# Four blocks of each down projection multiplied as plain 32-bit numbers

## The chip, the cores and the metric

The kernel runs on one core of a Trainium2 chip. The metric is the device time of one execution in microseconds (us). The median of the runs of the kernel before is 572.6 us (three runs, 572.45 to 572.87).

## The reference, cut to what matters

The program is a decoder trunk of two layers over 256 tokens of width 1024, in float32. Each layer has an attention sub-layer with two groups of heads and a feed-forward sub-layer. The change touches the last product of the second:

```
D_MODEL, SEQ, DEPTH, D_FF = 1024, 256, 2, 2816

def hybrid_layer(x, ...):
    h = rms_norm(x, g_attn_pre)
    proj = einsum('bsd,de->bse', h, w_in) + b_in
    ...                                       # attention of both head groups
    x = x + rms_norm(einsum('bse,ed->bsd', mix, w_out), g_attn_post)
    h = rms_norm(x, g_ffn_pre)
    f = silu(einsum('bsd,df->bsf', h, w_gate)) * einsum('bsd,df->bsf', h, w_up)
    x = x + rms_norm(einsum('bsf,fd->bsd', f, w_down), g_ffn_post)
    return x
```

## The kernel before, in words

The 256 tokens are two tiles (T = 2) of 128. All weights of a layer are cut into 46 blocks of 128 x 2048 numbers (1 MB each), in the order in which TensorE (PE) uses them: blocks 0 to 8 are the input projection, 9 to 12 the output projection, 13 to 34 the gate and up projections in six chunks of 512 columns, and 35 to 45 the down projection. A down block has two row tiles of 128 of the 2816 inner columns and all 1024 output columns. Blocks are numbered from 0 in each layer.

Every large product is made from rounded numbers. A number is split into a high part, the number rounded to the type `fp32r`, and a low part, what is left of it, rounded too. A product is the sum of three matmuls: high by high, high by low and low by high. For the weights ScalarE (ACT) writes the high part from the landed block (`hi`, line 550) and VectorE (DVE) subtracts it to get the low part (`lo`, line 803). The activations of the feed-forward sub-layer are transposed in 32 x 32 pieces by DVE and GpSimd (POOL, `exchange`), and then `hi_f` (line 585, ACT) and `lo_f` (line 1007, DVE) make the two parts of them.

SyncE (SP) loads the blocks in order into three places, `raw`. The parts lie in four places, `w_h` and `w_l`. Block b lies in place b mod 3 (and mod 4) as long as b is below `SKIP_AT` = 38; from 38 on it is (b - 46) mod 3 (and mod 4), so that the next layer's block 0 follows on without a seam. `before(b, RAW)` is the block that lay in b's raw place ahead of it. A load (`load_block`, line 352) waits until `lo` of that block is done, since the raw numbers are then no longer read. SP issues its loads one after the other, so a load that waits holds back those behind it. ACT's `hi` waits for the landing and until PE has used the block that lay in the same place of `w_h` and `w_l`. PE (`multiply`, line 1164) waits for `lo_ready` of a block and multiplies it with both token tiles; with its last matmul of a block it raises `block_used`.

In the down projection PE takes blocks 35 to 41 for token tile 0 and then 1, block by block, and blocks 42 to 45 first all for tile 0 and then all for tile 1. Ahead of block 35 it waits for the parts of the first four chunks of activations and ahead of block 42 for those of all (`f_landed`).

The order of the work on each engine is written out by hand in the code, and semaphores connect the engines.

Of the kernel before, what the change touches and what calls it, by code (L numbers as in the profile page):

```python
# [25 lines left out]
P = 128  # L26
# [29 lines left out]
BLOCKS += [("both", k, 4, LAST * BANK, BANK) for k in (0, 4)]  # L56
FIRST_DOWN = len(BLOCKS)
KF = FF // P
KF_OWN = 20
BLOCKS += [("down", k, 2, 0, D) for k in range(0, KF, 2)]  # L60
NB = len(BLOCKS)
PROJ_COLS = [(4 * GROUP, 256), (3 * GROUP, BANK), (GROUP, BANK), (0, BANK), (2 * GROUP, BANK)]


# [9 lines left out]
def slot(b, slots=SLOTS):  # L74
    return b % slots if b < SKIP_AT else (b - NB) % slots
# [89 lines left out]
def trunk(nc, x_in, b_in, g_attn_pre, g_attn_post, g_moba, g_swa, sinks_in,  # L165
# [3 lines left out]
    with ExitStack() as ctx:  # L169
# [6 lines left out]

        x = sb("x", [P, T, D])
        actT = {s: sb("actT_" + s, [P, D // P, SEQ], F32R) for s in "hl"}
        fT = {s: sb("fT_" + s, [P, KF_OWN, SEQ], F32R) for s in "hl"}
        raw = sb("raw", [P, RAW, BLOCK])  # L180
        w = {s: sb("w_" + s, [P, SLOTS, BLOCK], F32R) for s in "hl"}
        bias = sb("bias", [P, 2, BANK])
# [96 lines left out]

        HELD = [Order(names) for names in HOLDS]  # L280
        RAW_IN = [Order([b for b in range(NB) if slot(b, RAW) == n]) for n in range(RAW)]
        USED = Order([b for b in range(NB) if not completes(b, T - 1)])
        tiles = [(ph, t) for ph in range(2) for t in range(T)]
        X_READY, ROWS, SQ_X, R_X, R_Y = (Order(tiles) for _ in range(5))
# [6 lines left out]
        def turned(L, key):  # L291
# [7 lines left out]
        HIT = Order([("ht", 0, 0, 0), ("ht", 0, 0, 1), ("ht", 0, 1, 0), ("ht", 0, 1, 1), ("mix", SWA, 0),  # L299
                     ("mix", SWA, 1), ("mix", MOBA, 0), ("mix", MOBA, 1), ("ht", 1, 0, 0), ("ht", 1, 0, 1),  # L300
                     ("ht", 1, 1, 0), ("ht", 1, 1, 1)])
        F_PARTS = Order([(c, t) for c in range(FFN_CHUNKS) for t in range(T)])

        def transposed(name):

            if name[0] == "ht":
                return actT, 4 * name[3], 4, name[2]
            if name[0] == "mix":
                return actT, 4 * name[1], 4, name[2]
            if 4 * name[1] < KF_OWN:  # L310
                return fT, 4 * name[1], 4, name[2]
            return actT, 4 * name[1] - KF_OWN, KF - 4 * name[1], name[2]

        def f_blocks(c):

# [9 lines left out]

        def f_part(s, c, t):

            dst, k, nk, _ = transposed(("ft", c, t))
            return dst[s][:, k:k + nk, tokens(t)].rearrange("p k (i b) -> p k i b", b=32)

# [14 lines left out]
        @block.sync  # L345
        def _(sp):
            def place_free(sem, count):

                sp.wait_ge(sem, count)
                sp.sem_inc(places_free, 1)  # L350

            def load_block(L, b, wait=True):
                r = slot(b, RAW)
                if wait:
                    place_free(lo_ready, L * NB + before(b, RAW) + 1)
                sp.dma_start(raw[:, r, :], w_blocks[L, b]).then_inc(raw_in[r], 16)

            def load_bias(L, ci):
                col, n = PROJ_COLS[ci]
                sp.dma_start(bias[:, ci % 2, 0:n], broadcast(b_in[L, col:col + n], n)).then_inc(bias_in[ci % 2], 16)  # L360

            def load_sinks(L):
                sp.dma_start(sinks[:].rearrange("p j i -> p (j i)"), broadcast(sinks_in[L], HEADS)
                             ).then_inc(sinks_loaded, 16)

            def projected(L, ci, t):

                name = ("proj", ci, t)
                place_free(drained[BANK_OF[name]], HELD[BANK_OF[name]].done(L, name) + 1)

            def load_part(b, p):

                cols = early_cols(b, p)
                sp.dma_start(raw[:, b, cols], w_blocks[0, b, :, cols]).then_inc(part_in.get((b, p), raw_in[b]), 16)

            sp.dma_start(xT_row[0], xT_first_in).then_inc(xT_in_done[0], 16)
            for p in range(4):
                load_part(0, p)
            sp.dma_start(xT_row[1], xT_second_in).then_inc(xT_in_done[1], 16)
            load_part(1, 0)  # L380
            load_part(1, 1)
            load_block(0, 2, wait=False)
            load_bias(0, 0)
            sp.dma_start(cos[:], cos_in.rearrange("(t p) n -> p t n", p=P)).then_inc(tables_in, 16)
            sp.dma_start(sin[:], sin_in.rearrange("(t p) n -> p t n", p=P)).then_inc(tables_in, 16)
            sp.dma_start(x[:, 0, :], x_in[0, 0:P, :]).then_inc(x_in_done[0], 16)
            load_block(0, 3)
            sp.dma_start(x[:, 1, :], x_in[0, P:SEQ, :]).then_inc(x_in_done[1], 16)
            load_sinks(0)
            load_bias(0, 1)  # L390

            for L in range(depth):
                for b in range(RAW + 1, NB):
                    load_block(L, b)
                    if b == 6:
                        place_free(rows_ready, ROWS.done(L, (0, 1)))
                        sp.dma_start(gain_a[:, 0:GROUP], broadcast(g_moba[L], GROUP)).then_inc(gain_a_in, 16)
                        sp.dma_start(gain_a[:, GROUP:D], broadcast(g_swa[L], GROUP)).then_inc(gain_a_in, 16)

                        sp.dma_start(gain_b[:], broadcast(g_attn_post[L], D)).then_inc(gain_b_in, 16)  # L400
                    if b == 7:
                        projected(L, 0, 1)
                        load_bias(L, 2)
                    if b == 9:
                        projected(L, 1, 1)
                        load_bias(L, 3)
                    if b == 11:
                        projected(L, 2, 1)
                        load_bias(L, 4)
                    if b == 15:  # L410
                        projected(L, 4, 1)
                        sp.dma_start(gain_ffn, broadcast(g_ffn_pre[L], D)).then_inc(gain_ffn_in, 16)
                    if b == 24:
                        place_free(x_ready, X_READY.done(L, (0, 1)))
                        sp.dma_start(gain_b[:], broadcast(g_ffn_post[L], D)).then_inc(gain_b_in, 16)
                if L < depth - 1:


                    following = L + 1
                    place_free(rows_ready, ROWS.done(L, (1, 1)))  # L420
                    sp.dma_start(gain_a[:], broadcast(g_attn_pre[following], D)).then_inc(gain_a_in, 16)
                    load_bias(following, 0)
                    load_bias(following, 1)
                    load_sinks(following)
                    for b in range(RAW + 1):
                        load_block(following, b)
            sp.wait_ge(x_ready, X_READY.done(depth - 1, (1, 0)))
            sp.dma_start(out[0, tokens(0), :], x[:, 0, :]).then_inc(out_done, 16)
            for c in range(2):
                sp.wait_ge(half_ready, c + 1)  # L430
                cols = slice(c * BANK, (c + 1) * BANK)
                sp.dma_start(out[0, tokens(1), cols], x[:, 1, cols]).then_inc(out_done, 16)
            sp.wait_ge(out_done, 16 * 3)
# [3 lines left out]
        def _(pool):  # L437
# [62 lines left out]
            def exchange(L, c, t):  # L500

                pool.wait_ge(squares_ready[t], f_count(L, c))
                if L or c:
                    pool.wait_ge(f_lo_ready, F_PARTS.before(L, (c, t)) - 1)
                n = 32 * f_blocks(c)
                for i in range(4):
                    for j in range(4):
# [29 lines left out]
        def _(act):  # L537
            def hi(L, b, wait=True):

                r = slot(b, RAW)  # L540
                act.wait_ge(raw_in[r], RAW_IN[r].done(L, b) * 16)
                last = before(b)
# [247 lines left out]
        def _(dve):  # L790
# [8 lines left out]

            def lo(L, b):  # L800

                dve.wait_ge(hi_ready, L * NB + b + 1)
                nc.vector.tensor_tensor(w["l"][:, slot(b), :], raw[:, slot(b, RAW), :],  # L803
                                        w["h"][:, slot(b), :].bitcast(F32), ALU.subtract).then_inc(lo_ready, 1)

# [197 lines left out]

            def lo_f(L, c, t):

                dve.wait_ge(f_hi_ready, F_PARTS.done(L, (c, t)))
                nc.vector.tensor_tensor(f_part("l", c, t), f_view(c, t), f_part("h", c, t).bitcast(F32), ALU.subtract
                                        ).then_inc(f_lo_ready, 1)
# [142 lines left out]
        def _(pe):  # L1151
# [12 lines left out]
            def multiply(L, t, b, halves=(0, 1)):  # L1164
# [10 lines left out]
                else:  # L1175
                    names = [(m, col // BANK, t)]
                if halves[0] == 0:
                    if t == 0:
                        pe.wait_ge(lo_ready, L * NB + b + 1)
                    if first:  # L1180
                        for name in names:
                            claim(L, name)
                left, at = (fT, k0) if m == "down" else (actT, k0)
                if m == "down" and k0 >= KF_OWN:
                    left, at = actT, k0 - KF_OWN
                n = min(n, BANK)
                right = {s: w[s][:, slot(b), :].rearrange("p (k n) -> p k n", k=nk) for s in "hl"}
                steps = [(k, s, r, name) for k in range(halves[0] * nk // 2, (halves[-1] + 1) * nk // 2)
# [110 lines left out]

            def f_landed(L, c):  # L1300

                pe.wait_ge(f_lo_ready, F_PARTS.done(L, (c, T - 1)))

            def rows_landed(L, ph, t):
                for half in range(2):
# [179 lines left out]
```

## Time and profile before

| | |
|---|---|
| median of the runs | 572.6 us |
| the profiled execution | 572.25 us, span 570.3 us |
| PE busy | 562.4 us, 99% of the span |
| DVE busy | 375.0 us, 66% |
| ACT busy | 294.1 us, 52% |
| POOL busy | 226.5 us, 40% |
| DMA | 107.29 MB, mean 188 GB/s |
| granted TensorE clock, mean of the span | 0.999 |

The span is what the profiler saw of one execution; the execution's own time is 1.95 us longer. Engines work beside each other, so the busy times do not add up to the span. A PE record lasts from its start to the end of its last column in the pipeline, and the next one starts before that: the pace of the matmuls is read from one start to the next, and their mean duration is longer than the pace. PEld is the weight load that precedes each matmul. SPq is the queue of SP that issues the loads.

### The profile page before, as it was taken

The numbers are of one execution on the slowest core, as the hardware profiler recorded it, in microseconds if no ns is written. First come the engines' busy times: TensorE is split into PE (matmuls) and PEld (weight loads), VectorE is DVE, ScalarE is ACT, GpSimd is POOL, SyncE is SP. The second block draws the span as 40 slices with busy tenths as digits, with TensorE's granted clock in tenths as the row PEclk, the third lists the DMA queues.
The fourth block names the chain that finished last, engine by engine and source line by source line (L and its number), as shares of the span: only waits on it lengthen the run. The fifth ranks groups of instructions, "written<-read, shape, count | busy, mean of one in ns | idle before, by whom it ended". The sixth has DMA issues, their size and how long they took to land.

```text
span 570.3 us, 8117 instructions
## 1 busy us (share of the span) xinstructions
PE 562.4 (99%) x3011; PEld 462.9 (81%) x3011; DVE 375.0 (66%) x486; ACT 294.1 (52%) x420; POOL 226.5 (40%) x452
## 2 busy tenths in 40 slices
PE   8999999999999999999999999999999999999996
PEld 5877888888888888888888888888888888888884
DVE  5799895946755746365597987776845746734622
ACT  7575784664445353263546757574645354425420
POOL 1100001507797797840120000033297797785000
PEclk9999999999999999999999999999999999999999
DMA  8963624538555461478265443526575564352701
GB/s 300 379 216 136 239 97 165 221 132 314 188 215 202 167 222 31 190 295 300 91 240 199 158 167 124 210 75 221 222 258 204 170 217 180 117 221 87 283 1 74
DMA packets 18727, 107.29 MB, mean 188 GB/s; under 512 B 2816, under 2 KB 3072, under 8 KB 7168
## 3 DMA queue, kind: packets, MB, share of 16 engines
q1 hardware_dynamic: 18688, 106.78, 50.8%
q8 instruction: 24, 0.39, 0.3%
q14 instruction: 15, 0.12, 0.1%
HBM read 105.72 MB, written 1.05 MB: 187 GB/s over the span
## 4 chain that ended last, share of the span: by engine, by line
PE 95%; DVE 3%; DMA 1%; issue 0%; ACT 0%; DVEq 0%; POOLq 0%; SPq 0%; POOL 0%; ACTq 0%
PE bank L1194 85%; PE bank L1234 4%; PE bank L1219 2%; PE bank L1287 2%; PE bank L1260 2%; DMA raw<-in_w_blocks 1%; DVE w_l L803 1%; DVE bank L913 1%; DVE work L887 0%; DVE work L865 0%; DVE work L888 0%; DVE work L893 0%; DVE x L973 0%; DVE neg_max L913 0%; DVEq L169 0%
## 5 line engine op out<-in xcount | busy, mean ns | idle before, releaser
L803 DVE TENSOR_TENSOR w_l<-raw,w_h 128x2048 fp32r<-128x2048 f32 x90 | 206.1, 2296 | 112.5 <-ACT w_h L550 112.3
L550 ACT ACTIVATE w_h<-raw 128x2048 fp32r<-128x2048 f32 x90 | 171.8, 1914 | 109.2 <-PE bank L1194 91.5
L1194 PE MATMUL bank<-w_h,actT_h 128*128 128x512 f32 (+1 forms) x568 | 223.9, 394 | 0.0
L1194 PE MATMUL bank<-w_h,actT_l 128*128 128x512 f32 (+1 forms) x568 | 219.9, 387 | 0.0
L1194 PE MATMUL bank<-w_l,actT_h 128*128 128x512 f32 (+1 forms) x568 | 219.5, 387 | 0.0
L508 POOL COPY work<-work 32x128 f32<-32x128 f32 (+1 forms) x384 | 189.4, 493 | 75.6 <-DVE work L1000 59.8
L1194 PEld LDWEIGHTS bank<-w_h,actT_h 128*128 128x128 f32 x568 | 106.8, 188 | 22.8 <-issue 2.0
L1194 PEld LDWEIGHTS bank<-w_h,actT_l 128*128 128x128 f32 x568 | 106.7, 188 | 22.1
L1194 PEld LDWEIGHTS bank<-w_l,actT_h 128*128 128x128 f32 x568 | 106.9, 188 | 20.1
L495 POOL TENSOR_TENSOR norms<-norms,constants 128x1 f32<-128x1 f32 x8 | 1.5, 192 | 133.6 <-ACT bank L649 133.6
L1194 PE MATMUL bank<-w_h,fT_h 128*128 128x512 f32 x160 | 49.4, 390 | 0.0
L1194 PE MATMUL bank<-w_l,fT_h 128*128 128x512 f32 x160 | 49.3, 389 | 0.0
L1194 PE MATMUL bank<-w_h,fT_l 128*128 128x512 f32 x160 | 49.2, 389 | 0.0
L485 POOL TENSOR_TENSOR norms<-norms,constants 128x1 f32<-128x1 f32 x8 | 6.2, 776 | 74.6 <-ACT work L599 74.6
L1194 PEld LDWEIGHTS bank<-w_l,fT_h 128*128 128x128 f32 x160 | 30.0, 188 | 6.3
L1194 PEld LDWEIGHTS bank<-w_h,fT_l 128*128 128x128 f32 x160 | 30.0, 188 | 6.2
L1194 PEld LDWEIGHTS bank<-w_h,fT_h 128*128 128x128 f32 x160 | 30.0, 188 | 6.1
L622 ACT ACTIVATE work<-bank,neg_max 128x128 f32<-128x128 f32 (+1 forms) x64 | 26.0, 426 | 13.3 <-DVE neg_max L913 13.3
L1234 PE MATMUL bank<-ident,work 128*128 128x128 f32 x228 | 31.5, 274 | 0.7 <-DVE work L893 0.7
L1234 PEld LDWEIGHTS bank<-ident,work 128*128 128x128 f32 x228 | 26.8, 140 | 5.7 <-DVE work L893 1.1
L662 ACT ACTIVATE work<-bank,norms 128x512 f32<-128x512 f32 (+1 forms) x24 | 15.7, 653 | 28.2 <-PE bank L1194 28.2
L585 ACT ACTIVATE fT_h<-work 128x512 fp32r<-128x512 f32 x20 | 12.5, 624 | 34.1 <-POOL work L508 34.1
(77 smaller groups left out, 397.5 us busy)
## 6 DMA issues: line engine op xcount, KB each, us to landing
raw<-in_w_blocks SPq DMA_DIRECT2D x90, 1024.0 KB, 4.8
bias<-in_b_in SPq DMA_DIRECT2D x8, 256.0 KB, 5.8
raw<-in_w_blocks SPq DMA_DIRECT2D x4, 256.0 KB, 5.5
raw<-in_w_blocks SPq DMA_DIRECT2D x2, 512.0 KB, 7.9
x<-in_x SPq DMA_DIRECT2D x2, 512.0 KB, 10.8
gain_b<-in_g_attn_post SPq DMA_DIRECT2D x2, 512.0 KB, 7.2
bias<-in_g_ffn_pre SPq DMA_DIRECT2D x2, 512.0 KB, 6.9
gain_b<-in_g_ffn_post SPq DMA_DIRECT2D x2, 512.0 KB, 5.7
```

Source lines behind the costliest of these rows:

```text
L485: link(L, nc.gpsimd.tensor_tensor(ss_y[:, t, 0:1], ss_y[:, t, 0:1], eps, ALU.add))
L508: ins = nc.gpsimd.tensor_copy(crossed[t][32 * j:32 * j + 32, i * n:(i + 1) * n], squares[t][32 * i:32 * i + 32, j * n:(j + 1) * n])
L550: nc.scalar.activation(w["h"][:, slot(b), :], raw[:, r, :], ACT.Copy).then_inc(hi_ready, 1)
L585: nc.scalar.activation(f_part("h", c, t), f_view(c, t), ACT.Copy).then_inc(f_hi_ready, 1)
L622: last = nc.scalar.activation(probs[g, r][:, j, n * keys:(n + 1) * keys], bank[b][:, n * keys:(n + 1) * keys], ACT.Exp, bias=neg_max[:, g, ...
L662: nc.scalar.activation(silu[t][:, 0:n], bank[b][:, 0:n], ACT.Silu, scale=rstd_x[:, t:t + 1]).then_inc(drained[b] if c < LAST else last_sil ...
L803: nc.vector.tensor_tensor(w["l"][:, slot(b), :], raw[:, slot(b, RAW), :], w["h"][:, slot(b), :].bitcast(F32), ALU.subtract).then_inc(lo_re ...
L1194: ins = nc.tensor.matmul(bank[BANK_OF[name]][:, 0:n], left[s][:, at + k, tokens(t)], right[r][:, k, c * BANK:c * BANK + n], start=first an ...
L1219: ins = nc.tensor.matmul(bank[BANK_OF[name]][:, 0:n], actT[s][:, k, tokens(t)], right[r][:, k, :], start=first, stop=last and (s, r) == pr ...
L1234: ins = nc.tensor.transpose(out_[:, q * P:(q + 1) * P], src(q), ident[:])
L1260: ins = nc.tensor.matmul(bank[b][:, n * keys:(n + 1) * keys], qT[g][side, i, tokens(t)], kT[g][side, i if g == MOBA else 0, 0:keys], start ...
L1287: ins = nc.tensor.matmul(bank[b][rows, h * HEAD:(h + 1) * HEAD], probsT[g, r][:, j, at + side * HEAD:at + (side + 1) * HEAD], v[g][:, kb, ...
```

## The change

Blocks 35 to 38 of each layer, the list `WHOLE`, are no longer split. Neither `hi` nor `lo` is made of them, and the eight inner tiles of 128 that they meet (chunks 0 and 1 of the activations) are kept as one plain float32 tensor, `fT_whole`, which `hi_f` writes by a plain copy; `lo_f` leaves these chunks out. PE multiplies `fT_whole` with the landed block in its raw place: for each row tile and each half of the columns one plain matmul where there were three. PE waits for the landing of such a block instead of `lo_ready`, and a load into a raw place that such a block held waits for `block_used` instead of `lo_ready`. `fT` now holds the other 14 inner tiles. `SPLIT` and `F_LOWS` are counters of what is still split.

```diff
+WHOLE_CHUNKS = 2
+WHOLE_KF = 4 * WHOLE_CHUNKS
 BLOCKS += [("down", k, 2, 0, D) for k in range(0, KF, 2)]
 NB = len(BLOCKS)
+WHOLE = range(FIRST_DOWN, FIRST_DOWN + WHOLE_KF // 2)
...
-        fT = {s: sb("fT_" + s, [P, KF_OWN, SEQ], F32R) for s in "hl"}
+        fT = {s: sb("fT_" + s, [P, KF - WHOLE_KF, SEQ], F32R) for s in "hl"}
+        fT_whole = sb("fT_whole", [P, WHOLE_KF, SEQ])
...
         def f_part(s, c, t):
+            if c < WHOLE_CHUNKS:
+                return fT_whole[:, 4 * c:4 * c + 4, tokens(t)].rearrange("p k (i b) -> p k i b", b=32)
...
             def load_block(L, b, wait=True):
                 r = slot(b, RAW)
-                if wait:
-                    place_free(lo_ready, L * NB + before(b, RAW) + 1)
+                past = before(b, RAW)
+                if wait and past % NB in WHOLE:
+                    place_free(block_used, USED.n + USED.done(L + past // NB, past % NB))
+                elif wait:
+                    place_free(lo_ready, SPLIT.done(L + past // NB, past % NB))
                 sp.dma_start(raw[:, r, :], w_blocks[L, b]).then_inc(raw_in[r], 16)
...
             def exchange(L, c, t):
                 pool.wait_ge(squares_ready[t], f_count(L, c))
                 if L or c:
-                    pool.wait_ge(f_lo_ready, F_PARTS.before(L, (c, t)) - 1)
+                    past = (L, c - 1) if c else (L - 1, FFN_CHUNKS - 1)
+                    if past[1] < WHOLE_CHUNKS:
+                        pool.wait_ge(f_hi_ready, F_PARTS.done(past[0], (past[1], t)))
+                    else:
+                        pool.wait_ge(f_lo_ready, F_LOWS.done(past[0], (past[1], t)))
...
             def hi(L, b, wait=True):
+                if b in WHOLE:
+                    return
...
             def lo(L, b):
-                dve.wait_ge(hi_ready, L * NB + b + 1)
+                if b in WHOLE:
+                    return
+                dve.wait_ge(hi_ready, SPLIT.done(L, b))
...
             def lo_f(L, c, t):
+                if c < WHOLE_CHUNKS:
+                    return
                 dve.wait_ge(f_hi_ready, F_PARTS.done(L, (c, t)))
...
             def multiply(L, t, b, halves=(0, 1)):
...
                 if halves[0] == 0:
-                    if t == 0:
-                        pe.wait_ge(lo_ready, L * NB + b + 1)
+                    if t == 0 and b in WHOLE:
+                        pe.wait_ge(raw_in[slot(b, RAW)], RAW_IN[slot(b, RAW)].done(L, b) * 16)
+                    elif t == 0:
+                        pe.wait_ge(lo_ready, SPLIT.done(L, b))
...
+                if b in WHOLE:
+                    part = raw[:, slot(b, RAW), :].rearrange("p (k n) -> p k n", k=nk)
+                    for k in range(nk):
+                        for name in names:
+                            c = name[2]
+                            ins = nc.tensor.matmul(bank[BANK_OF[name]][:], fT_whole[:, k0 + k, tokens(t)],
+                                                   part[:, k, c * BANK:(c + 1) * BANK],
+                                                   start=first and k == 0, stop=False)
+                    if t == T - 1:
+                        ins.then_inc(block_used, 1)
+                        USED.tick(b)
+                    return
...
             def f_landed(L, c):
-                pe.wait_ge(f_lo_ready, F_PARTS.done(L, (c, T - 1)))
+                pe.wait_ge(f_hi_ready, F_PARTS.done(L, (WHOLE_CHUNKS - 1, T - 1)))
+                pe.wait_ge(f_lo_ready, F_LOWS.done(L, (c, T - 1)))
```

Two places show what stands on the engines. The first is SP's queue of loads in the feed-forward part of the first layer, from the loads of blocks 16 to 24 on, before:

```order
L356 DMA raw<-in_w_blocks 128x2048 [waits lo_ready] x9
L415 DMA gain_b<-in_g_ffn_post 128x1024 [waits x_ready]
L356 DMA raw<-in_w_blocks 128x2048 [waits lo_ready] x21
L421 DMA gain_a<-in_g_attn_pre 128x1024 [waits rows_ready]
L360 DMA bias<-in_b_in 128x256
```

And the same stretch of the changed program:

```order
L364 DMA raw<-in_w_blocks 128x2048 [waits lo_ready] x9
L423 DMA gain_b<-in_g_ffn_post 128x1024 [waits x_ready]
L364 DMA raw<-in_w_blocks 128x2048 [waits lo_ready] x13
L364 DMA raw<-in_w_blocks 128x2048 [waits block_used] x4
L364 DMA raw<-in_w_blocks 128x2048 [waits lo_ready] x4
L429 DMA gain_a<-in_g_attn_pre 128x1024 [waits rows_ready]
```

The 21 loads are those of blocks 25 to 45. The first 13, up to block 37, wait as before; the four behind them, blocks 38 to 41, now wait for `block_used` of blocks 37, 35, 36 and 38; the last four wait as before.

The second place is PE at the end of block 37 and the start of block 38 in the first layer, before:

```order
L1194 MATMUL bank<-w_h,fT_h 128x512 x2
L1194 MATMUL bank<-w_l,fT_h 128x512 x2
L1194 MATMUL bank<-w_h,fT_l 128x512 x2
L1194 MATMUL bank<-w_h,fT_h 128x512 [waits lo_ready]
L1194 MATMUL bank<-w_h,fT_h 128x512
L1194 MATMUL bank<-w_l,fT_h 128x512 x2
L1194 MATMUL bank<-w_h,fT_l 128x512 x2
```

And in the changed program blocks 36, 37 and 38 and the start of block 39:

```order
L1209 MATMUL bank<-raw,fT_whole 128x512 [waits raw_in0]
L1209 MATMUL bank<-raw,fT_whole 128x512 x7
L1209 MATMUL bank<-raw,fT_whole 128x512 [waits raw_in1]
L1209 MATMUL bank<-raw,fT_whole 128x512 x7
L1209 MATMUL bank<-raw,fT_whole 128x512 [waits raw_in1]
L1209 MATMUL bank<-raw,fT_whole 128x512 x7
L1224 MATMUL bank<-w_h,fT_h 128x512 [waits lo_ready]
L1224 MATMUL bank<-w_h,fT_h 128x512
```

A block is now 8 matmuls where it was 24, and blocks 37 and 38 wait for landings in the same raw place, number 1.

## Rows read from the trace of the kernel before

**Rows 1.** The page: busy time of each engine, its share, instructions

```profile
PE 562.4 (99%) x3011; PEld 462.9 (81%) x3011; DVE 375.0 (66%) x486; ACT 294.1 (52%) x420; POOL 226.5 (40%) x452
```

**Rows 2.** The page: the chain that ended last, by engine and by line

```profile
PE 95%; DVE 3%; DMA 1%; issue 0%; ACT 0%; DVEq 0%; POOLq 0%; SPq 0%; POOL 0%; ACTq 0%
PE bank L1194 85%; PE bank L1234 4%; PE bank L1219 2%; PE bank L1287 2%; PE bank L1260 2%; DMA raw<-in_w_blocks 1%; DVE w_l L803 1%; DVE bank L913 1%; DVE work L887 0%; DVE work L865 0%; DVE work L888 0%; DVE work L893 0%; DVE x L973 0%; DVE neg_max L913 0%; DVEq L169 0%
```

**Rows 3.** Busy time of each engine by stretch, the feed-forward parts of both layers

```profile
core 0: us, PE busy (x) PEld busy (x) DVE busy (x) ACT busy (x) POOL busy (x), PEclk, DMA share, GB/s
112.00:276.00 164.00, 164.00 (x729) 135.88 (x728) 92.32 (x69) 72.52 (x60) 100.25 (x195) 1.00 0.55 202
392.00:552.00 160.00, 160.00 (x711) 132.62 (x710) 89.59 (x68) 71.60 (x56) 92.69 (x194) 1.00 0.50 181
```

**Rows 4.** Instructions in order of time, PE, block 35 and block 36's start

```profile
start us, us, engine line op out<-in xcount [idle before <-releaser]
226.19 0.62 PE L1194 MATMUL bank<-w_h,fT_h 128*128 128x512 f32 x2
...
231.63 0.62 PE L1194 MATMUL bank<-w_h,fT_h 128*128 128x512 f32 x2
```

**Rows 5.** The same view, PE, two calls of scores and what follows

```profile
75.41 2.00 PE L1260 MATMUL bank<-kT,qT 64*128 64x256 f32 x16
77.33 0.50 PE L1194 MATMUL bank<-w_h,actT_h 128*128 128x512 f32 x1
77.67 0.39 PE L1194 MATMUL bank<-w_l,actT_h 128*128 128x512 f32 x1
```

**Rows 6.** The scores line, 75.30 to 75.60: count, ns min/median/max, first and last start

```profile
L1260 PE MATMUL bank<-kT,qT x2: 480/480/480, 75.4 to 75.4; 64*128 64x256 f32 x2
```

**Rows 7.** Groups by form, 227 to 244: a rounded product, the activations' subtraction

```profile
line engine op names shapes xcount | busy us, mean ns | idle before us <-releasers
L1194 PE MATMUL bank<-w_h,fT_h 128*128 128x512 f32 x25 | 7.8, 389 | 0.0
L1007 DVE TENSOR_TENSOR fT_l<-work,fT_h 128x512 fp32r<-128x512 f32 x2 | 1.4, 693 | 7.1 <-ACT fT_h L585 7.1
```

**Rows 8.** The page: groups of the weights' low and high parts

```profile
L803 DVE TENSOR_TENSOR w_l<-raw,w_h 128x2048 fp32r<-128x2048 f32 x90 | 206.1, 2296 | 112.5 <-ACT w_h L550 112.3
L550 ACT ACTIVATE w_h<-raw 128x2048 fp32r<-128x2048 f32 x90 | 171.8, 1914 | 109.2 <-PE bank L1194 91.5
```

**Rows 9.** In order of time: block 37's subtraction and the next loads' issue

```profile
222.96 2.36 DVE L803 TENSOR_TENSOR w_l<-raw,w_h 128x2048 fp32r<-128x2048 f32 x1 [0.29 <-ACT w_h L550]
...
225.41 0.81 SPq L356 DMA_DIRECT2D raw<-in_w_blocks  x2
```

**Rows 10.** The load line alone, 38 to 40 of both layers, with landings

```profile
L356 SPq DMA_DIRECT2D raw<-in_w_blocks x3: 328/366/368, 225.4 to 226.3; - x3
DMA to landing us min/median/max: 4.9/7.2/9.1
...
DMA to landing us min/median/max: 4.7/6.8/8.8
```

**Rows 11.** In order of time, PE: block 38's start

```profile
242.51 0.62 PE L1194 MATMUL bank<-w_h,fT_h 128*128 128x512 f32 x2
```

**Rows 12.** The page: DMA issues, KB each, median us to landing

```profile
raw<-in_w_blocks SPq DMA_DIRECT2D x90, 1024.0 KB, 4.8
```

**Rows 13.** Busy time by stretch, the end of the program (columns as above)

```profile
564.70:568.00 3.30, 0.00 (x0) 0.00 (x0) 2.17 (x4) 0.69 (x2) 0.74 (x2) 1.00 0.00 0
568.00:569.00 1.00, 0.00 (x0) 0.00 (x0) 0.00 (x0) 0.00 (x0) 0.00 (x0) 0.92 0.93 346
569.00:570.30 1.30, 0.00 (x0) 0.00 (x0) 0.00 (x0) 0.00 (x0) 0.00 (x0) 0.50 0.37 137
```

**Rows 14.** The warm-up matmuls alone, 1.5 to 5.6 and 6.08 to 6.8

```profile
L1228 PE MATMUL bank<-work x10: 574/634/634, 1.5 to 5.3; 128*128 128x512 bf16 x10
...
L1228 PE MATMUL bank<-work x4: 379/379/379, 5.9 to 6.5; 128*128 128x512 bf16 x4
```

More of the change, by code:

```diff
@@ L58 @@
 KF = FF // P
-KF_OWN = 20
+WHOLE_CHUNKS = 2
+WHOLE_KF = 4 * WHOLE_CHUNKS
 BLOCKS += [("down", k, 2, 0, D) for k in range(0, KF, 2)]
 NB = len(BLOCKS)
+WHOLE = range(FIRST_DOWN, FIRST_DOWN + WHOLE_KF // 2)
 PROJ_COLS = [(4 * GROUP, 256), (3 * GROUP, BANK), (GROUP, BANK), (0, BANK), (2 * GROUP, BANK)]
@@ L281, in trunk @@
         RAW_IN = [Order([b for b in range(NB) if slot(b, RAW) == n]) for n in range(RAW)]
+        SPLIT = Order([b for b in range(NB) if b not in WHOLE])
         USED = Order([b for b in range(NB) if not completes(b, T - 1)])
@@ L301, in trunk @@
                      ("ht", 1, 1, 0), ("ht", 1, 1, 1)])
+        F_LOWS = Order([(c, t) for c in range(WHOLE_CHUNKS, FFN_CHUNKS) for t in range(T)])
         F_PARTS = Order([(c, t) for c in range(FFN_CHUNKS) for t in range(T)])
@@ L309, in transposed @@
                 return actT, 4 * name[1], 4, name[2]
-            if 4 * name[1] < KF_OWN:
-                return fT, 4 * name[1], 4, name[2]
-            return actT, 4 * name[1] - KF_OWN, KF - 4 * name[1], name[2]
+            return fT, 4 * name[1] - WHOLE_KF, min(4, KF - 4 * name[1]), name[2]
         def f_blocks(c):
@@ L1182, in multiply @@
                             claim(L, name)
-                left, at = (fT, k0) if m == "down" else (actT, k0)
-                if m == "down" and k0 >= KF_OWN:
-                    left, at = actT, k0 - KF_OWN
+                left, at = (fT, k0 - WHOLE_KF) if m == "down" else (actT, k0)
+                if b in WHOLE:
[10 more added lines that the diff above has]
+                    return
                 n = min(n, BANK)
```

## The prediction, made before the changed kernel ran

> **What bounds the kernel now.** I read four views. First the busy times: PE 562.4 of 570.3 us, all other engines far below [rows 1]. Second the chain of waits: 95% of it is PE, 85% the one matmul line that every projection shares, and weight loads and their rounding make some 2% [rows 2]. Third a table by stage: from 112 to 276 us and from 392 to 552 us, the gate, up and down products of the two layers, PE is busy all of the time at a granted clock of 1.00, while DVE and ACT are busy for about half of it [rows 3]. So in the stage that the change touches PE waits for nobody. An instruction of PE that is added or made longer there lengthens the run by its whole time, and one taken from ACT, DVE or POOL shortens it by nothing. Last the order of the program, for who waits for whom, because a stage without any wait has only one thing to lose: its cover.
>
> **The products.** A down block has 2 row tiles, 2 halves of its columns and 2 token tiles, so 8 triples of rounded products, 24 matmuls of 512 columns. Block 35 starts at 226.19 and block 36 at 231.63: 5.44 us, 0.227 us a matmul [rows 4]. At 2.4 GHz 512 columns stream in 0.213, so 0.014 is a fixed cost of each.
>
> After the change the block has 8 plain matmuls. The trace has no plain product of this shape, but it has plain products: the attention scores read tensors that were never rounded. Two calls of `scores` issue 8 matmuls of 256 columns between 75.41 and 77.33, and the trace holds 16 records, so each plain product is two records [rows 5]. They have 64 rows, and the first two start together, at 75.4 both, and last 0.48 us [rows 6]: they stand on two halves of the array and run beside each other. Eight such pairs take 1.92 us; without 0.1 for the first after a wait and as much for the change back, seen as a step of 0.34 where 0.23 is usual [rows 4, 5], a pair takes 0.215. For 256 columns that is two cycles a column at 2.4 GHz. So a plain product is two records of two cycles a column: for 512 columns 2 x 0.427, and with the fixed cost of a full-array product 2 x 0.440 = 0.88 us. The block takes 8 x 0.88 = 7.04 instead of 5.44, 1.60 more. Four blocks in each of two layers: 8 x 1.60 = 12.8 us.
>
> Bounds: without the fixed cost, as the pairs alone read (2 x 0.215 for 512 columns), 6.88 a block and 11.5 in all. With two whole rounded steps, 0.454 a record, 7.26 and 14.6. I take 12.8, as the full-array row is the nearer shape. The records' own durations, 0.389 rounded [rows 7] and 0.48 plain [rows 6], are latencies and no pace.
>
> The pairs could be read otherwise: if the array served them one after the other, a plain product would cost half. "FP8 and Floating Point Precision" of the Trainium skill, section "TensorE Precision Notes", gives true fp32 four passes through the array. That is the first reading, and it speaks against this change, four passes in place of three products. By it alone the estimate is 4 x 0.213 = 0.853 a product, 6.83 a block, 11.1 in all. The start times of rows 6 say the same.
>
> **What ACT, DVE and POOL lose.** Eight roundings of 1.91 and eight subtractions of 2.30 go [rows 8], and eight of the 0.69 us subtractions of the activations [rows 7]. That is 15.3 us of ACT and 23.9 of DVE. Their cover was complete, so I cost all of it at nothing. POOL's exchange waits for the copy alone instead of the subtraction behind it, earlier by 0.69 and off the path: nothing.
>
> **The wait that the change makes.** A raw place is now free only when PE has used the block that lies in it. Before, it was free once DVE had subtracted, long ahead of PE. With three places a block normally follows the one three before it. But the numbering restarts at block 38 (`SKIP_AT`), and there the place of 38 is (38 - 46) mod 3 = 1, as is 37 mod 3. Block 38 follows block 37, its direct neighbour in PE's order. In the order of SP the first of the four loads that wait for `block_used` is that of 38, and in the order of PE its product is the next after that of 37. So PE finishes 37, then the load starts, then PE waits for all of it.
>
> Before, that load was issued at 225.41, when the subtraction of block 37 ended (222.96 + 2.36) [rows 9]. It landed 4.9 us later [rows 10], and PE came to 38 only at 242.51 [rows 11]: 12 us of cover, all of it lost. The price of a layer: from the start of the next slot to the end of 37's last matmul 0.16 (0.389 minus 0.227); to the issue 0.09 [rows 9]; the landing; then 0.1 for a first product after a wait. The landing has an exact precedent: 38, 39 and 40 are issued in one go today too, and land after 4.9, 7.2 and 9.1 us in the first layer and 4.7, 6.8 and 8.8 in the second [rows 10]; a lone load takes 4.8 [rows 12]. With 4.9 the stall is 5.25, in two layers 10.5 us. Bounds: 10.1 with 4.7, and 18.9 if the three landed together at 9.1.
>
> Queued behind the waiting load on SP are 39 and 40, whose places are long free. Counted from the issue of 38's load, 39 is issued at 0.43 and lands at 7.6; ACT 1.92 and DVE 2.30 make it ready at 11.9. PE starts 38 at 5.0 and ends it at 12.1, so 39 is just in time, with 0.2 to spare. By the same count 40 is ready at 14.3 (needed at 17.5), 41, which waits for 38, at 21.5 (needed at 23.0), and the last chunk of activations at about 27 (needed at 28.4). No second wait, but little room; I cost it at 0, at most 0.5 a layer.
>
> **The clock.** The stall leaves PE without work for about 5.1 us. After the last matmul at 564.7 the granted clock is 1.00 until past 568 and 0.50, the 1.2 GHz level, from 569 on; 0.92 in the microsecond between puts the fall at about 568.8, 4.2 us after the end of work [rows 13]. At the start ten warm-up matmuls, from 1.5 to 5.3 us, take 0.634 each where later ones take 0.379 [rows 14]: the rise came some 4.2 us after work began. So a fall within a stall of 5.1 is as likely as not; one fall and one rise are too few to say more. Each fall costs half of about 4.2: 2.1 us. I take one of the two stalls: 2.1; bounds 0 and 4.2.
>
> **Sum.** Against the profiled execution's own 572.25 us (span 570.3 and 1.95 around it): 12.8 + 10.5 + 0 + 2.1 = 25.4, so 597.65. The median of the runs shown, 572.6, is 0.35 above that execution: 598.0. Its own range is from 11.5 + 10.1 = 21.6 (594.2) to 14.6 + 10.6 + 4.2 + 1.0 = 30.4 (603.0).
>
> **Rivals.**
> - *38's load is not late*, so that only the products count: 572.6 + 12.8 = 585.4. For it: 12 us of cover today [rows 9 to 11]. Against it: the order of SP, where that load waits for PE. Chance 0.04.
> - *The three loads share the queues evenly* and 38 lands with the last, at 9.1 us: 4.2 more a layer, and a fall in each stall: 598.0 + 8.4 + 2.1 = 608.5. For it: they are issued within a microsecond. Against it: the same three landed one after the other twice [rows 10]. Chance 0.05.
> - *The pairs are served in turn*, and a full-height plain product costs two steps of 0.22: 3.5 a block, 7.7 less a layer; but 38 then ends at 8.5 and 39 is ready at 11.9, so a second wait of 3.4 joins the 5.25: 0.95 more a layer, 574.5. Against it: the start times of rows 6. Chance 0.05.
> - *The other side: a plain product streams its columns once*, its two records beside each other, 0.227: 1.82 a block, 14.5 less a layer, against the stall of 5.25 and a second one of 5.1 for 39: 4.15 less a layer, 564.3. It decides from a product under 0.40 us; above that the two waits eat the gain. For it: nothing but that its rows are latencies. Against it: the 0.215 of a pair of 256 columns. Chance 0.03.
>
> **How the numbers follow.** The forecast has 0.83. The range needs 0.8 of the chance, so its own bounds, 594.0 to 603.0, nearly suffice; I widen the lower end to 593.0 and leave the rivals out. Faster by over 0.2% (1.1 us, about what a measurement here can tell from no change): 0.03. Within it: 0.02, a part of the third rival. Slower: 0.95.
>
> **What would show it.** In the changed profile: block 35 to block 36 about 7.0 us apart, with 16 records of some 0.44 step; a gap on PE of about 5.2 us between 37 and 38 in each layer, ended by the DMA of raw weights, and 38's load issued within 0.3 us after the last matmul of 37; 38 to 39 without a gap; ACT lower by some 15 us and DVE by some 24; a granted clock under 1.00 after one or both of the gaps. A step of 0.22 for a record would prove the products cheap; no gap before 38 would prove the order misread.

## The result, and the profile after

The changed kernel takes 598.94 us (median of four runs, 598.4 to 599.63), where the kernel before takes 572.74 (572.45 to 573.49): a ratio of 1.0455, 95% interval 1.0443 to 1.0468, or 26.2 us more. The forecast was 598.0. The sum came out close, but two of its terms were off by more than the total, one each way; the last sections say which.

The lines of the changed kernel's page that answer to [rows 1, 2] are the busy times, the granted clock in 40 slices of 14.9 us, and the chain by engine and by line. Lines of the code have moved: L1224 is the rounded product, L1209 the plain one.

```profile
PE 579.7 (97%) x2947; PEld 452.8 (76%) x2947; DVE 351.8 (59%) x470; ACT 278.7 (47%) x412; POOL 198.5 (33%) x452
...
PEclk9999999999999999989999999999999999998999
...
PE 95%; DVE 3%; DMA 2%; issue 0%; DVEq 0%; POOLq 0%; ACT 0%; POOL 0%; ACTq 0%; SPq 0%
PE bank L1224 74%; PE bank L1209 10%; PE bank L1264 4%; PE bank L1249 2%; PE bank L1317 2%; PE bank L1290 2%; DMA raw<-in_w_blocks 2%; PE bank L1258 1%; DVE w_l L819 1%; DVE bank L929 1%; DVE work L903 0%; DVE work L881 0%; DVE work L904 0%; DVE work L909 0%; DVE x L989 0%
```

ACT has 15.4 us less to do and DVE 23.2, and the run is longer all the same. PE's busy time grew by 17.3 us, its idle time by 9.6 (597.2 - 579.7 against 570.3 - 562.4), and two slices show a granted clock below nine tenths of full speed. The DMA of the weights has grown from 1% of the chain to 2%. The view of who waited for whom, for PE alone (us in total, times, longest), names the wait:

```profile
PE bank L1209 <- DMA raw<-in_w_blocks: 9.8, 2, 4.9
```

Before, PE had no such wait in the feed-forward part at all [rows 3]. In order of time, PE at blocks 37 and 38 of the first layer, and then of the second (start, us from the first start to the last end, and in brackets the idle time ahead):

```profile
244.78 2.31 PE L1209 MATMUL bank<-raw,fT_whole 128*128 128x512 f32 x5
252.00 10.20 PE L1209 MATMUL bank<-raw,fT_whole 128*128 128x512 f32 x16 [4.92 <-DMA raw<-in_w_blocks]
261.64 1.03 PE L1224 MATMUL bank<-w_h,fT_h 128*128 128x512 f32 x2
...
538.54 1.02 PE L1209 MATMUL bank<-raw,fT_whole 128*128 128x512 f32 x2
544.40 8.83 PE L1209 MATMUL bank<-raw,fT_whole 128*128 128x512 f32 x16 [4.84 <-DMA raw<-in_w_blocks]
```

The last record of 37 ends at 247.09 (244.78 + 2.31), and 38 starts at 252.00. Block 39 follows without idle time. Block 38 has 16 records as 37 has, but they take 10.20 and 8.83 us; at full pace they would take 7.03. What the loads did in that gap, in order of time, and then the load line alone with its landings:

```profile
247.18 1.28 SPq L364 DMA_DIRECT2D raw<-in_w_blocks  x3
254.63 1.91 ACT L564 ACTIVATE w_h<-raw 128x2048 fp32r<-128x2048 f32 x1 [26.41 <-DMA raw<-in_w_blocks]
256.58 2.29 DVE L819 TENSOR_TENSOR w_l<-raw,w_h 128x2048 fp32r<-128x2048 f32 x1 [27.05 <-ACT w_h L564]
...
L364 SPq DMA_DIRECT2D raw<-in_w_blocks x3: 328/366/367, 247.2 to 248.1; - x3
DMA to landing us min/median/max: 4.8/7.0/9.0
```

Loads 38, 39 and 40 go out together as in [rows 10], but 21.8 us later in the run, 0.09 after the last matmul of 37. They land one after the other, as before. Block 39 is ready at 258.87, 11.7 us after the issue. Last the busy times by stretch around the two gaps (columns as in [rows 3]; the figure after POOL's count is the granted clock):

```profile
226.30:247.00 20.70, 20.70 (x49) 8.93 (x47) 2.44 (x5) 1.62 (x3) 8.87 (x36) 1.00 0.00 0
247.10:252.00 4.90, 0.00 (x0) 0.00 (x0) 0.00 (x0) 0.00 (x0) 0.00 (x0) 0.94 0.76 273
252.00:258.20 6.20, 6.20 (x8) 2.58 (x9) 1.62 (x1) 3.03 (x2) 0.00 (x0) 0.50 0.69 292
258.20:262.00 3.80, 3.80 (x11) 1.69 (x9) 2.96 (x2) 0.79 (x1) 0.00 (x0) 1.00 0.02 4
539.60:544.40 4.80, 0.00 (x0) 0.00 (x0) 0.00 (x0) 0.00 (x0) 0.00 (x0) 1.00 0.74 276
544.40:544.90 0.50, 0.50 (x1) 0.30 (x2) 0.00 (x0) 0.00 (x0) 0.00 (x0) 1.00 1.20 508
544.90:548.30 3.40, 3.40 (x5) 1.35 (x4) 0.00 (x0) 1.44 (x1) 0.00 (x0) 0.50 1.01 426
```

In the gap every engine of the core stands still; only the DMA works. In the first layer the clock falls shortly before 38 starts and stays at 1.2 GHz for 6.2 us of it, in the second it falls 0.5 us after the start and stays low for 3.4. While it is low, 8 and 5 records pass where about 14 and 8 would.

So the profile gives three terms. Products: 18 records from 226.33 on take 7.89 us, the last of them 0.59, so the step is (7.89 - 0.59) / 17 = 0.429 and a block of 16 takes 6.87 in place of 5.44 [rows 4]: 8 x 1.43 = 11.4 us. Gaps: from the end of 37's last step (its last record lasts 0.59 and ends at 247.09, so 246.93) to 252.00 it is 5.07, and by the same count 5.00 in the second layer: 10.1. Clock: 10.20 - 7.03 = 3.17 and 8.83 - 7.03 = 1.80: 5.0. Together 26.5, where the spans differ by 26.9 and the medians by 26.2.

### The profile page after: what moved, and what is told of

Its sections match the earlier page's. It is cut to its first block, busy times and chain, and to the rows that moved or that the text cites. A ratio compares the mean times of both kernels' runs of the same rounds, so it can differ in the third digit from the quotient of the medians.

```text
span 597.2 us, 7957 instructions
## 1 busy us (share of the span) xinstructions
PE 579.7 (97%) x2947; PEld 452.8 (76%) x2947; DVE 351.8 (59%) x470; ACT 278.7 (47%) x412; POOL 198.5 (33%) x452
## 4 chain that ended last, share of the span: by engine, by line
PE 95%; DVE 3%; DMA 2%; issue 0%; DVEq 0%; POOLq 0%; ACT 0%; POOL 0%; ACTq 0%; SPq 0%
PE bank L1224 74%; PE bank L1209 10%; PE bank L1264 4%; PE bank L1249 2%; PE bank L1317 2%; PE bank L1290 2%; DMA raw<-in_w_blocks 2%; PE bank L1258 1%; DVE w_l L819 1%; DVE bank L929 1%; DVE work L903 0%; DVE work L881 0%; DVE work L904 0%; DVE work L909 0%; DVE x L989 0%
## 5 line engine op out<-in xcount | busy, mean ns | idle before, releaser
L819 DVE TENSOR_TENSOR w_l<-raw,w_h 128x2048 fp32r<-128x2048 f32 x82 | 187.9, 2295 | 155.8 <-ACT w_h L564 155.6
L564 ACT ACTIVATE w_h<-raw 128x2048 fp32r<-128x2048 f32 x82 | 156.8, 1915 | 152.9 <-DMA raw<-in_w_blocks 85.1
L1224 PE MATMUL bank<-w_h,actT_h 128*128 128x512 f32 (+1 forms) x552 | 217.6, 394 | 0.0
L1224 PE MATMUL bank<-w_h,actT_l 128*128 128x512 f32 (+1 forms) x552 | 213.6, 387 | 0.0
L1224 PE MATMUL bank<-w_l,actT_h 128*128 128x512 f32 (+1 forms) x552 | 213.3, 386 | 0.0
L520 POOL COPY work<-work 32x128 f32<-32x128 f32 (+1 forms) x384 | 161.3, 420 | 84.7 <-DVE work L1016 69.0
L1224 PEld LDWEIGHTS bank<-w_h,actT_h 128*128 128x128 f32 x552 | 103.8, 188 | 21.7 <-issue 2.0
L1224 PEld LDWEIGHTS bank<-w_h,actT_l 128*128 128x128 f32 x552 | 103.7, 188 | 21.6
L1224 PEld LDWEIGHTS bank<-w_l,actT_h 128*128 128x128 f32 x552 | 103.9, 188 | 19.6
L1209 PE MATMUL bank<-raw,fT_whole 128*128 128x512 f32 x128 | 60.6, 635 | 9.8 <-DMA raw<-in_w_blocks 9.8
L1209 PEld LDWEIGHTS bank<-raw,fT_whole 128*128 128x128 f32 x128 | 25.9, 204 | 43.3 <-issue 31.7
L1224 PE MATMUL bank<-w_h,fT_h 128*128 128x512 f32 x112 | 36.8, 398 | 0.0
L1224 PE MATMUL bank<-w_l,fT_h 128*128 128x512 f32 x112 | 35.8, 389 | 0.0
L1224 PE MATMUL bank<-w_h,fT_l 128*128 128x512 f32 x112 | 35.8, 389 | 0.0
L1005 DVE SCALAR_TENSOR_TENSOR work<-bank,norms,work 128x512 f32<-128x512 f32 (+1 forms) x24 | 16.6, 699 | 20.8 <-ACT work L676 18.0
L970 DVE TENSOR_TENSOR work<-bank,gain_b 128x512 f32<-128x512 f32 x16 | 10.8, 688 | 25.7 <-ACT work L613 25.7
## 6 DMA issues: line engine op xcount, KB each, us to landing
x<-in_x SPq DMA_DIRECT2D x2, 512.0 KB, 10.3
```

The lines of the kernel that those rows point to most:

```text
L520: ins = nc.gpsimd.tensor_copy(crossed[t][32 * j:32 * j + 32, i * n:(i + 1) * n], squares[t][32 * i:32 * i + 32, j * n:(j + 1) * n])
L564: nc.scalar.activation(w["h"][:, slot(b), :], raw[:, r, :], ACT.Copy).then_inc(hi_ready, 1)
L1005: nc.vector.scalar_tensor_tensor(f[t][:, 0:n], up, rstd_x[:, t:t + 1], silu[t][:, 0:n], ALU.mult, ALU.mult).then_inc(drained[b], 1)
L1209: ins = nc.tensor.matmul(bank[BANK_OF[name]][:], fT_whole[:, k0 + k, tokens(t)], part[:, k, c * BANK:(c + 1) * BANK], start=first and k == ...
L1224: ins = nc.tensor.matmul(bank[BANK_OF[name]][:, 0:n], left[s][:, at + k, tokens(t)], right[r][:, k, c * BANK:c * BANK + n], start=first an ...
```

## The experiments

The theory: the loss has three parts, the dearer products, the gap that comes from 38 lying in 37's place, and the clock that falls in that gap; the work taken from ACT and DVE is worth nothing. The rivals: the relief is worth something and hides part of a larger loss; the loss goes with the plain blocks as such (PE's switch between kinds of product, a lower clock under plain products) and not with the place.

**The renumbering moved, in the changed kernel** (`after_skip35`).

```diff
-SKIP_AT = 38
+SKIP_AT = 35
```

> The changed kernel with the renumbering of the places moved from block 38 to block 35, so that 38 follows 35 in its raw place and not 37. If the gap before 38 comes from that shared place, both gaps and both falls of the clock go and only the products are left: 16 records of 0.429 us a block, 6.86 in place of 5.44, eight blocks, 11.4 us, so 572.7 + 11.4 = 584.1 us. If the work taken from ACT and DVE is worth something, it shows here as a time below 584.1. If the gap has another cause (the landing itself, the switch of PE between kinds of product), it stays and the time is near 599.

Measured: 584.05 us against 572.73, ratio 1.0199, interval 1.0184 to 1.0214: 11.3 us more. The page's busy times and clock, and PE in order of time from block 37 to 39:

```profile
PE 574.0 (99%) x2947; PEld 451.3 (77%) x2947; DVE 351.5 (60%) x470; ACT 279.0 (48%) x412; POOL 198.5 (34%) x452
...
PEclk9999999999999999999999999999999999999999
...
239.59 14.76 PE L1209 MATMUL bank<-raw,fT_whole 128*128 128x512 f32 x34
253.78 1.03 PE L1224 MATMUL bank<-w_h,fT_h 128*128 128x512 f32 x2
```

The 34 records run through from 37 to 39 without a gap, at a step of (14.76 - 0.59) / 33 = 0.429, and the clock stays. What is left is the price of the products. ACT and DVE have 15.1 and 23.5 us less to do than before, about as in the change, and PE does not gain from it: 11.3 measured, 11.4 counted for the products alone. The profiled execution, with a span 12.1 us longer than before, has a wait of 0.6 us on PE that is in neither the profile before nor that of the change, but it comes at 19.9 us from the start, long ahead of the changed blocks. So what the relief gains is a few tenths of a microsecond at most.

**The same renumbering in the kernel before** (`before_skip35`), the same edit.

> The kernel before with the same renumbering at block 35, as a control. No wait reaches PE in that stretch before, so it should not move: 572.7 us, within 1. If the renumbering by itself costs or gains, the difference has to be taken off the run with the changed products.

Measured: 572.64 against 572.73, ratio 1.0002, interval 0.9993 to 1.0012. The renumbering by itself costs nothing, so nothing is to be taken off the run above.

**Two plain blocks a layer** (`one_chunk`).

```diff
-WHOLE_CHUNKS = 2
+WHOLE_CHUNKS = 1
```

> Two plain blocks a layer, 35 and 36, in place of four. Block 37 is split again, so the load of 38 waits for the subtraction of 37 as before the change, and no gap opens. By the theory of products plus a gap at 37 and 38: four blocks by 1.43 us, 5.7, so 578.4 us and a granted clock of 1.00. If the loss goes with the number of plain blocks alone, half of 26.2: 585.8 us.

Measured: 578.44, ratio 1.0097, interval 1.008 to 1.0114: 5.7 us more, 1.43 a block. The page's busy times:

```profile
PE 568.5 (99%) x2979; PEld 457.0 (79%) x2979; DVE 363.3 (63%) x478; ACT 286.3 (50%) x416; POOL 204.4 (35%) x452
```

Of the span of 576.8 us PE is idle for 8.3, where it was 7.9 before and 17.5 in the change. A loss in proportion to the plain blocks would have been 13.1. With the numbering left as it was in the change, the gap is gone, since 37 is split again. So the gap belongs to two neighbours in one place and not to plain products or to the number 38.

**PE kept busy in the gap** (`fill`).

```diff
                 for b in range(FIRST_DOWN, NB - 4):
+                    if b == FIRST_DOWN + 3:
+                        for _ in range(22):
+                            nc.tensor.matmul(bank[5][:], masks[:, 0, :], masks[:].rearrange("p a n -> p (a n)"),
+                                             start=True, stop=True)
                     multiply(L, 0, b)
```

> The changed kernel with 22 extra matmuls of 512 bf16 columns (0.216 us each, 4.75 us, results not read) between blocks 37 and 38, in the time in which PE has no work. If the granted clock falls because PE stands idle in the gap, it stays at 1.00 and the 5.0 us go that block 38 loses at the lower level in both layers: 594.0 us, with the gap before 38's landing still there. If the fall belongs to the plain products themselves, the clock falls all the same and the time stays near 599.

Measured: 594.69 (594.66 to 594.76), 4.25 us less than the change. The clock, and PE in order of time in the first layer, with block 38 of the second as the last line:

```profile
PEclk9999999999999999999999999999999999999999
...
247.45 4.91 PE L1474 MATMUL bank<-masks 128*128 128x512 bf16 x22
252.59 7.13 PE L1209 MATMUL bank<-raw,fT_whole 128*128 128x512 f32 x16 [0.23 <-DMA raw<-in_w_blocks]
259.32 0.85 PE L1224 MATMUL bank<-w_h,fT_h 128*128 128x512 f32 x2
...
542.00 7.13 PE L1209 MATMUL bank<-raw,fT_whole 128*128 128x512 f32 x16 [0.18 <-DMA raw<-in_w_blocks]
```

Work whose results nobody reads makes the kernel faster. The time from 37 to 38 is as long as in the change (247.45 to 252.59), but the clock stays at 1.00 and block 38 takes 7.13 in both layers instead of 10.20 and 8.83. So PE's standing idle is what makes the clock fall, and the plain products run at full clock. "TensorE: Matmul & The Clock Gate" of the Trainium skill, in its section "What's actually happening", says that the gate follows how busy PE has been; this run agrees with it. The 4.25 is a little less than the 5.0 of the profile: block 38 starts some 0.07 later here after its block 37 and takes 0.1 longer, in each layer; that explains 0.3. The rest is within the spread of the changed kernel's runs, 1.2 us.

**Half of the plain products** (`half`). The products are the disputed price of the third and fourth rival, and a cheap plain product cannot be had, so products are left out.

```diff
-                    for k in range(nk):
+                    for k in range(1):
```

> Leaves out half of the plain products (the second row tile of each of the four blocks), so that a block costs 3.43 us of PE, the price it would have if plain products cost half. Places as in the change, so 38 still follows 37. Theory: 8.0 us less a layer for the products, the gap of 5.05 stays, and 38 now ends before 39 is ready (landing, rounding and subtraction, 11.9 us after the issue of 38's load), a second wait of 3.5; the lower clock in block 38 is hidden in that wait. 0.5 a layer more than before: 573.8 us, up to 577 if the clock is still low in block 39. If no second wait appears, 8.0 less and 5.05 more a layer and half of the clock's loss: about 569.

Measured: 573.54 against 572.75, ratio 1.0013, interval 1.0003 to 1.0022. PE in order of time from the end of block 37, and the stretch of block 38:

```profile
234.72 1.88 PE L1209 MATMUL bank<-raw,fT_whole 128*128 128x512 f32 x4
241.49 5.40 PE L1209 MATMUL bank<-raw,fT_whole 128*128 128x512 f32 x8 [4.89 <-DMA raw<-in_w_blocks]
248.25 0.74 PE L1224 MATMUL bank<-w_h,fT_h 128*128 128x512 f32 x2 [1.36 <-DVE w_l L819]
...
241.50:246.90 5.40, 5.39 (x8) 2.02 (x8) 1.00 (x1) 2.38 (x2) 0.00 (x0) 0.68 0.79 332
```

By the count of products PE has 16 us less to do than before (8 x (5.44 - 3.43)), and the run is no faster. The second wait is there: PE starts 39 only at 248.25, when DVE's subtraction is done, 11.6 us after 38's load could go out (236.60, the end of 37, and 0.09). It is 1.36 long and not 3.5, because block 38 ran in part at the lower clock (a mean of 0.68) and ended later; the time at which 39 can start is the same.

**Half of the products, 38 behind 35** (`half_skip35`): both edits together.

> The same half of the products left out, with the renumbering at block 35, so that 38 follows 35. Theory: no gap before 38, 8.0 us less a layer, but 39's load waits for 36 and comes 2.3 us late after rounding and subtraction: 5.7 less a layer, 561.3 us. If what the waits cost is hidden in full, 556.7. The difference to the run with 38 behind 37 is then what that place costs when the products are cheap.

Measured: 562.52, ratio 0.9814, interval 0.9798 to 0.983, 1.2 us above the expected 561.3. The waits of PE in this run, us in total, times and longest:

```profile
PE bank L1224 <- DVE w_l L819: 4.6, 2, 2.3
```

These are the two waits of 2.3 for block 39 that were counted; the gap before 38 is gone. The same products in the other place cost 11 us more (573.54 - 562.52), in which there is no difference of arithmetic at all.

**A quarter of the products** (`quarter`).

```diff
-                    for k in range(nk):
-                        for name in names:
+                    for k in range(1):
+                        for name in (names if first else names[:1]):
```

> Leaves out three of four plain products (a quarter more is kept in block 35, which opens the sums), so that blocks 36 to 38 cost 1.72 us of PE and block 35 3.43. Places as in the change. Theory: 13.2 us less a layer for the products, the gap of 5.05 and a second wait of 5.2 for block 39: 2.9 less a layer, 566.8 us; up to 573 if the clock falls in both waits and block 39 runs at the lower level. The point at which cheap products pay, 0.40 us a product, 3.2 us a block, then lies between this run and the one with half of the products.

Measured: 570.99, ratio 0.9964, interval 0.9951 to 0.9976. By stretch, around the two waits of the first layer; then the start of block 39 in that layer, and a stretch of the second layer that lies in its block 39:

```profile
230.00:236.70 6.70, 3.60 (x9) 1.33 (x7) 0.00 (x0) 0.00 (x0) 5.64 (x26) 1.00 0.26 84
236.80:250.40 13.60, 8.93 (x16) 5.27 (x17) 5.86 (x3) 6.08 (x4) 0.96 (x5) 0.50 0.93 370
250.50:256.00 5.50, 5.50 (x26) 4.52 (x25) 3.74 (x3) 3.95 (x4) 0.00 (x0) 1.00 0.84 310
...
245.25 1.22 PE L1224 MATMUL bank<-w_h,fT_h 128*128 128x512 f32 x2 [2.96 <-DVE w_l L819]
...
523.50:526.80 3.30, 3.30 (x9) 2.58 (x8) 2.07 (x2) 1.91 (x1) 0.00 (x0) 0.50 1.00 353
```

In the first layer two gaps with little work between them keep the clock low for 13.6 us, and block 39 runs at half speed from 245.25 to 250.40; in the second layer 39 does so for 3.3 us. Half of the 5.15 and 3.3 us is 4.2, just what the time lies above the 566.8 that the waits alone give, inside the band that was named for it. Between `half` (0.43 us a product, were they all made) and `quarter` (0.27, on the mean of the four blocks) the line from 573.54 to 570.99 crosses the kernel before at about 0.38: an estimate of the point below which plain products would pay in this place. A plain product takes 0.858.

No run that makes all the products points to a version that beats the kernel before: with the place mended the plain blocks still cost 11.3 us.

## Why the prediction was right, and where it was not

*What bounds the kernel.* Right. Taking 15 us from ACT and 23 from DVE moved nothing that the runs could show (`after_skip35`), and every microsecond added on PE arrived at the end (`one_chunk`, 5.7 for four blocks).

*The products.* The mechanism was right, the size was off: 12.8 was forecast, 11.4 is measured (11.3 by `after_skip35`). Two records of two cycles a column it is; but the step that added the fixed 0.014 of a rounded full-array product to each record failed. A plain record takes 0.429, what the pairs of [rows 5] had given without it, and the forecast had named that as its lower bound (11.5; the measured price lies 0.1 below). I had held the full-array row to be the nearer shape; the nearer row was the one with the same kind of number. By the four passes that "FP8 and Floating Point Precision" of the Trainium skill states in its section "TensorE Precision Notes" the estimate was 0.853 a product. The trace agrees with it: two measured steps are 0.858.

*The gap.* Right in place, cause and size: 5.25 forecast, 5.07 and 5.00 measured, 10.1 where 10.5 was forecast. The landing was 4.8 and 4.7 in place of 4.9. The forecast also counts 0.1 for a first product after a wait; here that lies in block 38 itself (7.13 in `fill` against 7.03), so by the forecast's own count the gaps are 10.3 and the clock 4.8. `after_skip35` and `one_chunk` show that it is the shared place.

*Block 39 just in time.* Forecast ready 11.9 us after the issue, measured 11.7. At full clock block 38 would have ended at 252.00 + 6.87 = 258.87, the very moment at which 39 was ready. In `fill`, where 38 does run at full clock, 39 follows without a wait. `half` and `quarter` show the wait that stands behind it.

*The clock.* This step was the weak one. One fall of 2.1 us was forecast, from a single fall and a single rise; there were two, of 3.17 and 1.80, 5.0 in all, above the bound of 4.2 that I had set. Two things in it missed. The forecast held a fall in a stall for as likely as not and counted one of two; the clock fell both times, though in the second layer only after the stall, 0.5 us into block 38. And it took the rise to come as long after work began as at the start of the program, 4.2 us: in the second layer it came after 3.9 (544.4 to 548.3), in the first after 6.2 (252.0 to 258.2), and there the lower level held for 6.8 in all. Why the clock came back later in the first layer stays open.

*The sum.* 25.4 forecast, 26.5 by the profile: products 1.4 too high, gaps 0.4 too high, the clock 2.9 too low. The errors are of opposite sign, so that the total hit within 1 us is partly luck.

*The rivals.* That 38's load is not late fell with the gap. That the three loads share the queues fell with the landings of 4.8, 7.0 and 9.0. That products cost half or less fell with the step of 0.429; what they would have given was tried: 573.5 for half (574.5 forecast), and a point of decision of 0.38 where 0.40 was forecast. The fourth rival's 564.3 was too low in kind, since it left out the clock: `quarter` lies 4.2 above its own sum, and the lower clock in block 39 accounts for that.

## What to carry to other kernels

When a buffer is freed by its last reader instead of by a copy made of it, look up which block follows in the same place, above all where a numbering wraps: two neighbours in one place turn a load that was hidden by 12 us into a stall of a whole load. Price a new kind of matmul by a row with the same number type, even of another shape. Look also at what a stall of PE does to its clock: here each stall of 5 us cost 1.8 or 3.2 us beyond its own length, since the clock fell and the work behind it ran at half speed, while the waits of 2.3 us in `half_skip35` left the clock at 1.00.

## What the runs showed of the hardware

A plain product of 512 columns takes two records of 0.429 us, 0.003 over their streaming time at 2.4 GHz, while a rounded one takes 0.227, 0.014 over; why the rounded one pays more was not tried. The clock can fall after PE has started again: in the second layer it fell at 544.9, 0.5 us into block 38. And 22 matmuls whose results nobody reads, put into each gap, gave back 4.25 us.
